# A sample stage's loads, its ring of buffers and its first output tiles rearranged in a hybrid decoder step

## The diff under test

At the end of the prompt's mixers, ScalarE's queue asks for the states and for the values of sequence 0. Keys of sequence 1 on and values of sequence 1 on share one ring of three buffers, in the order in which they are used; the keys of 2 and the values of 1 are asked for before the stage waits for the mixers' stores. The work on the states stands one sequence earlier. The output weight is loaded in quarters from the middle of the stage on and is split into its parts there. Transposes and products of output tiles 0 and 1 stand between the halves of sequences 5, 6 and 7, tile 2 is transposed and tiles 2 and 3 are blended in the stage, and `project_out` starts its products at tile 2. Several buffers have new places, the blend works in place, and the scratch space for software DMA is set to 8192 bytes.

```diff
+K0_AT, V0_AT, C0_AT = 12288, 22656, 28288
+B_AT, A_AT, SMALL_AT, C_AT, LAST_AT = 32512, 37632, 42752, 46464, 52480
...
+                if g + 1 == T.count:
+                    act.wait_ge(s["scores"], T.count)
+                    for a in range(3):
+                        act.wait_ge(v_ready[a], NCH)
+                    for h in range(MH):
+                        act.dma_start(K.Cs[:].rearrange("p (b h) c -> p b h c", h=MH)[:, :, h, 0:MD],
+                                      K.ins["state_C"][:, h].rearrange("b d e -> d b e")).then_inc(K.C_in, 16)
+                    load_window(act, K.v_first, K.ins["cache_v"], 0, K.v_first_in)
...
+    def products(self, pe, t, e, out):
+        cols, p = slice(512 * e, 512 * e + 512), t % 2
 
         def split(k):
-            if e == 0 and k % 2 == 0:
+            if t == e == 0 and k % 2 == 0:
                 pe.wait_ge(self.w_lo_ready[k // 2], 1)
 
         if e == 0:
-            pe.wait_ge(self.lo_ready, 1)
-        split_products(self.K.nc, bank[4 + e][:],
-                       [(self.mT_hi[:, 0, k], self.mT_lo[:, 0, k], self.w_hi[:, k, cols], self.w_lo[:, k, cols])
-                        for k in range(KC)], self.prod_mm, split, part=part)
+            pe.wait_ge(self.lo_ready, t + 1)
+        if t:
+            pe.wait_ge(self.added, 2 * t + e - 1)
+        split_products(self.K.nc, out, [(self.mT_hi[:, p, k], self.mT_lo[:, p, k], self.w_hi[:, k, cols], self.w_lo[:, k, cols])
+                                        for k in range(KC)], self.prod_mm, split)
+
+    def add(self, dve, t, e, out):
+        x = self.xt[t % 3]
+        if e == 0:
+            dve.wait_ge(self.x_in[t % 3], 16 * (t // 3) + 16)
+        dve.wait_ge(self.prod_mm, 2 * t + e + 1)
+        self.K.nc.vector.tensor_tensor(x[:, 512 * e:512 * e + 512], x[:, 512 * e:512 * e + 512], out, ALU.add).then_inc(self.added, 1)
...
-        for b in range(DEC_B + 1):
-            if b:
-                order += [("p", b - 1, i) for i in range(4)]
+        for b in range(DEC_B):
+            if b in (5, 6):
+                order += [("m", b - 5, e) for e in range(2)]
+            order += [("p", b, i) for i in range(4)]
+        order += [("m", 2, e) for e in range(2)]
...
+class Ring:
+
+    HOMES = 3
+
+    def __init__(self):
+        order = [("k", 1), ("k", 2)]
+        for b in range(1, DEC_B):
+            order.append(("v", b))
+            if b + 2 < DEC_B:
+                order.append(("k", b + 2))
+        self.order = order
+        self.place = {g: n for n, g in enumerate(order)}
+        self.landing, counts = {}, [0] * self.HOMES
+        for n, (kind, b) in enumerate(order):
+            counts[n % self.HOMES] += 16 if kind == "k" else 32
+            self.landing[kind, b] = counts[n % self.HOMES]
+
+    def home(self, kind, b):
+        return self.place[kind, b] % self.HOMES
+
+    def before(self, kind, b):
+        n = self.place[kind, b] - self.HOMES
+        return self.order[n] if n >= 0 else None
...
+            def used(kind, b):
+                if kind == "k":
+                    sp.wait_ge(s["scores"], 4 * b + 3)
+                else:
+                    sp.wait_ge(s["summed"], b + 1)
+
+            def load(kind, b):
+                if R.before(kind, b):
+                    used(*R.before(kind, b))
+                landed = ring_in[R.home(kind, b)]
+                if kind == "k":
+                    load_keys(sp, kin(b), K.ins["cache_kt"], b, landed)
+                else:
+                    load_window(sp, vin(b), K.ins["cache_v"], b, landed)
+
             sp.dma_start(vnew[:], K.proj[VK, S0:S0 + NS, :]).then_inc(s["vnew_in"], 16)
-            load_v(0)
+            load("k", 2)
+            load("v", 1)
+            mixers_stored(sp)
             for kind, name in ((KK, "k"), (VK, "v")):
                 sp.dma_start(K.o[f"win_{name}_sample"][0].rearrange("b s h d -> b s (h d)")[:, WB - DEC_T:WB, :],
                              K.proj[kind, S0:S0 + NS, :].rearrange("(b t) c -> b t c", b=DEC_B)).then_inc(s["rows_out"], 16)
-            for b in range(DEC_B - 1):
-                if b + 2 < DEC_B:
-                    sp.wait_ge(s["scores"], 4 * b + 3)
-                    load_k(b + 2)
-                if b == 5:
-                    sp.wait_ge(s["fin"], 16 * 3)
-                    sp.wait_ge(s["C_out"], 16 * MH)
-                    sp.wait_ge(K.state_out, 16)
-                    O.load(sp, 0)
-                    O.load_w(sp, 0)
-                if b:
-                    sp.wait_ge(s["summed"], b)
-                load_v(b + 1)
-                if b == 5:
-                    for q in range(1, 4):
-                        O.load_w(sp, q)
-                    O.load(sp, 1)
-                if b == 4:
-                    sp.wait_ge(s["hb_ready"], 1)
-                    sp.dma_start(K.mix[S0:S0 + NS, AW:D], obs[:]).then_inc(s["fin"], 16)
-                    sp.wait_ge(s["n_rows"], 1)
-                    sp.dma_start(K.o["n_sample"][0].rearrange("b h d -> (b h) d"), n32[:]).then_inc(s["fin"], 16)
-                    sp.dma_start(K.o["n_prompt"][0, 0], qs[0:MH, 0:MD]).then_inc(s["fin"], 16)
-            sp.wait_ge(s["summed"], DEC_B - 1)
-            for t in range(3):
-                O.load_x(sp, t)
+            load("k", 3)
+            load("v", 2)
+            load("k", 4)
+            load("v", 3)
+            sp.wait_ge(s["hb_ready"], 1)
+            sp.dma_start(K.mix[S0:S0 + NS, AW:D], obs[:]).then_inc(s["fin"], 16)
+            sp.wait_ge(s["n_rows"], 1)
+            sp.dma_start(K.o["n_sample"][0].rearrange("b h d -> (b h) d"), n32[:]).then_inc(s["fin"], 16)
+            sp.dma_start(K.o["n_prompt"][0, 0], qs[0:MH, 0:MD]).then_inc(s["fin"], 16)
+            used("v", 0)
+            O.load_w(sp, 1)
+            O.load_w(sp, 2)
+            load("k", 5)
+            sp.wait_ge(s["fin"], 16 * 3)
+            O.load_w(sp, 0)
+            sp.wait_ge(s["C_out"], 16 * MH)
+            O.load_w(sp, 3)
+            O.load(sp, 0)
+            load("v", 4)
+            O.load_x(sp, 0)
+            load("k", 6)
+            sp.wait_ge(K.state_out, 16)
+            O.load(sp, 1)
+            load("v", 5)
+            O.load_x(sp, 1)
+            load("k", 7)
+            load("v", 6)
+            load("v", 7)
...
-            pool.wait_ge(s["scores"], 3)
-            for h in range(MH):
-                pool.dma_start(by_head[:, :, h, 0:MD], K.ins["state_C"][:, h].rearrange("b d e -> d b e")).then_inc(s["C_in"], 16)
+            mixers_stored(pool)
...
-            pool.wait_ge(s["scores"], 4 * 6 + 3)
-            for q in range(2):
+            pool.wait_ge(s["hb_ready"], 1)
+            for q in (1, 0):
...
+            for b in range(1, DEC_B):
+                if b in (6, 7):
+                    hi(b - 6)
                 probs(b - 1)
                 exps(b)
-                if b == 3:
+                if b == 2:
                     act.wait_ge(s["own"], MEAN_SQUARE)
                     own.link(A(sm[:, 3], sm[:, 2], ACT.Ln))
                     own.link(A(sm[:, 4], sm[:, 3], ACT.Exp, scale=-0.5))
-            O.exp(act, 0)
+                if b == 5:
+                    act.wait_ge(s["C_new"], 12)
+                    O.round(act, 2)
+                    O.round(act, 3)
+                if b in (5, 6):
+                    O.exp(act, b - 5)
             probs(DEC_B - 1)
-            O.round(act, 2)
-            O.hi_first(act, 0, bank)
-            O.exp(act, 1)
-            O.round(act, 3)
-            O.hi_first(act, 1, bank)
             O.exp(act, 2)
+            hi(2)
+            O.exp(act, 3)
...
+            second_half(2)
+            first_half(4)
             second_half(3)
-            O.chain = Chain(dve, O.own)
-
-            def first_weights():
-                O.shift(dve, O.chain, 0)
-                O.combine(dve, O.chain, 0)
-
-            for b in range(5, DEC_B):
-                first_half(b)
-                second_half(b - 1, first_weights if b == DEC_B - 1 else None)
-            def first_tile():
-                O.lo_first(dve, 0, bank)
-                O.rest(dve, v, 2)
-                O.shift(dve, O.chain, 1)
-                O.rest(dve, v, 3)
-                O.combine(dve, O.chain, 1)
-                O.lo_first(dve, 1, bank)
-                O.shift(dve, O.chain, 2)
-                O.combine(dve, O.chain, 2)
-
-            second_half(DEC_B - 1, first_tile)
+            first_half(5)
+            second_half(4)
+            O.rest(dve, v, 2)
+            O.rest(dve, v, 3)
+            blended(0)
+            first_half(6)
+            lo(0)
+            second_half(5)
+            blended(1)
+            first_half(7)
+            lo(1)
+            second_half(6)
+            for e in range(2):
+                O.add(dve, 0, e, bank[OP[e]][:])
+
+            def last_tiles():
+                blended(2)
+                O.add(dve, 1, 0, bank[OP[0]][:])
+                lo(2)
```

(147 more changed lines are left out.)

126 lines of the change are left out of this document (50 added, 76 removed).

## The computation

```python
def dilated_attention_sample(q, kc, vc):                  # per window / dilation of DILATED
    idx = W + ti[:, None] - dil * j[None, :]
    s = jnp.einsum('bthd,btjhd->bthj', q, kc[:, idx])
    p = jnp.exp(s - mx); den = jnp.sum(p, axis=-1)
    o = jnp.einsum('bthj,btjhd->bthd', p, vc[:, idx])
    outs.append(o / den[..., None]); lses.append(mx[..., 0] + jnp.log(den))
    return combine_by_denominator(outs, lses)

def mixer_block(h, pos, past, ...):
    att = dilated_attention_prompt(qa, ka, va)            # prompt
    att = dilated_attention_sample(qa, kc, vc)            # samples, kc, vc = cache + new rows
    hb, C1, n1, m1 = mlstm_chunkwise(qb, kb, vb, ig, lf, C0, n0, m0, chunk)
    mix = jnp.concatenate([att, hb], axis=-1)
    return jnp.einsum('btc,cd->btd', mix, w_out), ...
# then: x = x + mixer_block(rms_norm(x)); x = x + mlp(rms_norm(x)); rms_norm
```

## Baseline

| | us |
|---|---|
| median of 3 runs | 2768.32 |
| lowest, highest | 2767.07, 2768.46 |
| profiled execution, its own time | 2770.26 |
| its span in the trace | 2768.4 |
| TensorE busy in the span | 2615.6 (94%) |
| VectorE busy in the span | 1780.3 (64%) |
| ScalarE busy in the span | 1045.1 (38%) |
| GpSimd busy in the span | 685.4 (25%) |

### One profiled run, no edit

One profiled execution on the slowest core, in us unless ns is written; L12 is line 12 of the kernel. 1 busy time (PEld: TensorE's weight loads), 2 busy tenths in 40 slices (PEclk: granted clock), 3 DMA queues, 4 the chain that ended last, 5 costly groups with the idle time before them and its releaser, 6 DMA issues. The chain is left out here.

```text
span 2768.4 us, 44506 instructions
## 1 busy us (share of the span) xinstructions
PE 2615.6 (94%) x16803; PEld 2209.4 (80%) x16803; DVE 1780.3 (64%) x3800; ACT 1045.1 (38%) x1927; POOL 685.4 (25%) x585
## 2 busy tenths in 40 slices
PE   7999999999899996779989999899999999999997
PEld 6888788878777784558867888799998888778886
DVE  6722566332688884467667766765555677887778
ACT  4312333010566773123355555555553112221113
POOL 1167212120255453121210000100002333333232
PEclk9999999999999998889999999999999999999999
DMA  4367543264455547967846877778859777887672
GB/s 186 140 213 271 192 149 128 96 207 142 131 173 160 157 160 261 373 249 274 309 139 228 273 266 266 263 256 302 299 199 351 271 252 243 274 300 237 217 263 88
DMA packets 341548, 620.08 MB, mean 224 GB/s; under 512 B 38303, under 2 KB 241187, under 8 KB 327638
## 3 DMA queue, kind: packets, MB, share of 16 engines
q1 hardware_dynamic: 271980, 521.85, 54.5%
q10 hardware_dynamic: 68218, 91.38, 9.2%
q0 software_dynamic: 1152, 4.19, 0.4%
HBM read 446.84 MB, written 237.61 MB: 247 GB/s over the span
## 5 line engine op out<-in xcount | busy, mean ns | idle before, releaser
L3551 DVE TENSOR_TENSOR mlp_acc<-mlp_acc,bank 128x512 f32<-128x512 f32 x440 | 298.5, 684 | 141.4 <-PE bank L2839 135.7
L2837 PE MATMUL bank<-mlp_wd,mlp_u_hi 128*128 128x512 f32 x896 | 350.4, 391 | 8.8 <-DVE mlp_acc L3551 5.1
L2838 PE MATMUL bank<-mlp_wd,mlp_u_hi 128*128 128x512 f32 x896 | 349.2, 390 | 0.0
L2839 PE MATMUL bank<-mlp_wd,mlp_u_lo 128*128 128x512 f32 x896 | 349.2, 390 | 0.0
L3320 ACT ACTIVATE mlp_u_hi<-mlp_u_raw 128x768 fp32r<-128x768 f32 x126 | 113.1, 946 | 446.6 <-POOL mlp_u_raw L3188 446.2
L2837 PE MATMUL bank<-mlp_h_hi,mlp_wu_hi 128*128 128x272 f32 x896 | 259.2, 289 | 9.3 <-DVE mlp_h_lo L3409 4.8
L2838 PE MATMUL bank<-mlp_h_lo,mlp_wu_hi 128*128 128x272 f32 x896 | 258.8, 289 | 0.0
L2839 PE MATMUL bank<-mlp_h_hi,mlp_wu_lo 128*128 128x272 f32 x896 | 258.0, 288 | 0.0
L292 PE MATMUL p_bank<-p_w_hi,p_hT_hi 128*128 128x512 f32 x640 | 250.4, 391 | 7.8 <-DVE p_stage L836 7.8
L294 PE MATMUL p_bank<-p_w_hi,p_hT_lo 128*128 128x512 f32 x640 | 249.1, 389 | 0.0
L293 PE MATMUL p_bank<-p_w_lo,p_hT_hi 128*128 128x512 f32 x640 | 249.1, 389 | 0.0
(11 more groups left out here) (444 smaller groups left out, 5935.4 us busy)
## 6 DMA issues: line engine op xcount, KB each, us to landing
mlp_wd<-wd SPq DMA_DIRECT2D x31, 2048.0 KB, 8.3
mlp_wd<-wd SPq DMA_DIRECT2D x32, 1536.0 KB, 7.4
mlp_u_raw<-u SPq DMA_DIRECT2D x256, 128.0 KB, 2.4
out_win_k_sample<-in_cache_k SPq DMA_DIRECT2D x48, 680.0 KB, 8.2
out_win_v_sample<-in_cache_v SPq DMA_DIRECT2D x48, 680.0 KB, 8.9
mlp_wu_raw<-in_w_up SPq DMA_DIRECT2D x31, 1024.0 KB, 6.2
p_w_raw<-in_w_tok SPq DMA_DIRECT2D x10, 2048.0 KB
wd<-mlp_un_hi SPq DMA_DIRECT2D x21, 896.0 KB, 4.4
```

Of the source, the lines that this page charges most:

```text
L2837: nc.tensor.matmul(out, ah, bh, start=fresh and k == 0, stop=False, skip_group_check=not fresh)
L2838: nc.tensor.matmul(out, ah, bl, start=False, stop=False, skip_group_check=not fresh)
L2839: ins = nc.tensor.matmul(out, al, bh, start=False, stop=k == n - 1, skip_group_check=not fresh)
L3551: v.tensor_tensor(a, a, b[:], ALU.add).then_inc(summed, 1)
```

## A guess before measuring

The sample stage was taken as bound by its transfers, DMA engines 0.96 busy. Terms: 12 + 12.7 - 6 - 1 = about 18 us faster, so 2750 us, between 2738 and 2764 us; faster 0.88.

## On the chip

New time over old: 1.0072, so slower.

| | before | after |
|---|---|---|
| median, us | 2768.03 (4 runs) | 2788.46 (4 runs) |
| lowest to highest, us | 2767.07 to 2768.46 | 2784.36 to 2790.18 |
| ratio to before, 95% interval | | 1.0072 [1.0055, 1.0090] |
| profiled execution's own time, its span, us | 2770.26, 2768.4 | 2784.36, 2782.5 |

The change made the kernel 0.72% slower, 20 us by the medians; the forecast was 18 us faster. The rest up to 20 us is in no trace.

What follows compares the result with a forecast made beforehand.

Steps and rivals of the forecast that it cites:

- 3 us off TensorE's tail: Sample stage, behind the last value load: tile 0 has left the tail and tile 1's weight is already split, about 3 us.
- the 1 us for ScalarE's issues: End of the mixers: ScalarE issues the early loads ahead of its last copies, 1 us given back.
- Filling the idle transfer time: Just before and in the sample stage: early loads fill 4.2 and 4.9 us of idle transfer time, 9 us gained.
- One more tile is done where TensorE idles: Output stage to sample stage: one more tile is done inside the stage, where TensorE idles, 12.7 us off.
- The hole in the output stage: Output stage's opening, 3.7 us idle in 14: grows by 6 us with only half a product ahead of the norm transposes.
- The strongest way to the other side: Ring of three and in-order queue open transfer gaps: thirteen loads at 2.5 us cost 32 us, giving 2783 us; slower 0.07.

## Looking back

### Why the prediction was wrong

The forecast was 18 us faster, from a stage end 12 us earlier (9 us of idle transfer time filled, 3 us off TensorE's tail), a tile of 12.7 us moved out of the output stage, less 6 us for a longer hole at that stage's opening and 1 us for ScalarE's issues. Measured: 0.72% slower, ratio 1.0072 [1.0055, 1.0090].

**The main cause: the 4.5 MB of early loads hold up the transfers that ScalarE has to issue at the end of the mixers.** The sample stage's first TensorE instruction came at 1085.1 us in place of 1072.3; counted from the mixers' last four probability transposes the way there grew from 13.0 to 26.5 us, 13.6 us more, where the two profiled spans differ by 14.1. Counted from the same point, ScalarE's last copy in the mixers came 7.8 us later, the five small loads behind it took 6.6 us longer to issue, and the stage began 1.4 us after the last of them (2.1 us before the change). The same 1.4 us stand there in all kernels with early loads that leave these five on ScalarE. The way took 11.4 and 13.0 us without early loads, 16.0 with the 2.5 MB of values alone early, 22.6 and 22.8 with all 4.5 MB asked for by GpSimd, 25.6 to 26.5 with all of them asked for by ScalarE. It is not in proportion to the bytes (the values are over half of them and brought 3.0 us), and whether bytes or packets set it was not separated.

**The step that failed first is the 1 us for ScalarE's issues.** Two of six issues took 5.64 and 3.50 us, ScalarE's last copy in the mixers had to wait until all six were out, and the four small loads right behind it held ScalarE for 8.8 us in place of 2.75. I had priced an issue as if the queues were empty, and had not looked at what else at the mixers' end goes through them. By the Trainium skill, Perfetto Trace Analysis, section "DMA Instruction — HWDGE (DVE, Sync)", a sequencer is free for its next instruction only once all descriptors of its transfer are generated; the traces agree, with ScalarE idle 10.9 us ahead of that copy. But a free ScalarE would not have been enough: with GpSimd issuing the early loads the way was still 22.8 us, as one of the four small loads then took 11.5 us to issue, and with the small loads ahead of them too, the mixers' last store of 256 KB took 19.5 us to land and ScalarE waited 15.7 us for it. The Trainium skill, DMA: Bandwidth & Descriptors, section "Issuing engines are not separate DMA queues", says that transfers of all issuing engines interleave on the same 16 DMA engines, and here the small loads' landing went from 4.2 us to 10.0 and 16.3; it also calls the issue time usually small beside the transfer, which did not hold here: one load of 512 KB took 5.64 us to issue, and 512 KB at the 382 GB/s that the sample stage reached before the change are by my estimate 1.4 us of transfer.

**Filling the idle transfer time: half right, and read from the wrong stretch.** I had counted 4.2 us of free transfer time in the 8 us ahead of the stage. The early loads were issued before that, from 1059.3 us on, where the kernel before has its DMA engines 0.96 busy, and 4.5 MB are by my estimate some 12 us of transfer at 382 GB/s: most of them could only delay what stood beside them, and the forecast had no term for that. The stretch of the stage up to its last values did carry 9.2 us less of transfer (113.4 us of DMA busy against 122.6 over its first 126 and 127.7 us). But the ring of three opened a gap: the values of sequence 2 were asked for at 1117.3 us, when the scores of sequence 2 had freed their buffer, and the DMA engines stood 0.30 busy from 1104 to 1118 us, 9.8 us idle. Idle time in the stretch went from 5.1 to 12.6 us, so it got only 1.7 us shorter. With these values in a place of their own the stage was 3.7 us shorter, but with two other repairs beside it, it was not (154.4 us).

**"One more tile is done where TensorE idles": wrong place.** The idle was early in the stage, the tiles are late. From 1187 to 1233.8 us TensorE was busy 44.4 of 46.8 us and the transfers 0.53: the products of tiles 0 and 1 stand in a stretch that TensorE bounds. The part behind the transfers took 29.3 us against 25.6, where I had forecast 3 us less. In sum the sample stage took 155.3 us against 153.3 and ended 14.7 us later, where 12 us earlier was forecast.

**The hole in the output stage: 6 us forecast, 12 measured.** With one tile less the stage took 211.8 us against 211.9. The 3.7 us of idle that I started from are the wait of 4.0 us at the barrier ahead of the stage's first product; it grew to 6.5 us. New in the stage are 7.2 us of waiting for the first tile's norm and 2.4 us for ScalarE's copy of it. The 7.2 us are there because the second norm's gain is asked for behind the eight stores of the samples' attention and only half a product stands ahead of it: with the gain as the first transfer they were 1.8 us, the stage took 205.9 us and the kernel went from 1.0072 to 1.0046. All idle time of TensorE in the stage went from 9.1 to 17.4 us. Its busy time fell by 8.4 us only (202.8 to 194.4) where I had counted 12.7 for the tile. Behind the first new wait the eight norm transposes took 1.97 us in place of 1.07, behind the second the first eight matmuls started 0.43 us apart in place of 0.23, and the stage's granted clock was 0.94 against 0.98; and the tile's own eight norm transposes, about 1 us, which the 12.7 contained, are still done in this stage.

**The strongest way to the other side was named, but as the wrong mechanism.** I had put 32 us on gaps of the ring, 2.5 us on each of thirteen loads; two of those thirteen wait for no earlier load, and the largest gap was 3.7 us by the experiment that closes it. The 2783 us of that way are near the measured 2788 by luck.

**What the early loads buy.** They are not a mistake by themselves. Taken out, the stage started in time and then took 176.3 us, since TensorE waited 20.1 us for the states behind 7.5 MB of keys and values; the kernel's ratio to the one before was 1.0097. With only the values early the stage took 177.6 us, so its gain comes from the states. The change puts TensorE's product with the states ahead of the first sequence's values, one sequence earlier than before, so it needs the states early, and it pays for that in the mixers. Closing the ring's gap did not help there (174.6 us). With three repairs at once (early loads by GpSimd, one buffer more, the gain first) it came to 1.0028 [1.0017, 1.0040]. Not tried: the states alone early, the states as the first transfer of the stage, or the small loads in fewer packets. The scratch space of 8192 bytes for software DMA is in all changed kernels and was not tried alone; GpSimd's issues of the states took 0.9 us each with either size. So it stays open whether the new order of work can be faster than the old.

### What to carry to other kernels

Bytes loaded ahead of a barrier are free only if nothing small that the barrier or the next stage waits for is in the queues with them: list the small loads and the last stores of that stretch first, take the price of an issue from a row with full queues, not with empty ones, and read how busy the DMA engines are at the moment at which the new loads will be issued. A load that is small in bytes can be large in packets. Work moved "into idle time" has to land in the very stretch where the bounding engine idles; read the busy share of TensorE and of the DMA engines there, not over the stage. When a stage loses work at its front, look at what its first result waits for, here a 512 KB gain behind eight stores.

### What the runs showed of the hardware

- Issuing a 512 KB load of 512-byte rows took 0.41 us as the first of four and 5.64 us as the third, with 2.5 MB of keys already under way; ScalarE, which issued it, started none of its own work between 1060.8 us and the issue of the last of its six early loads at 1072.1.
- Four loads of 16 KB took 2.75 us to issue with half-idle DMA engines, 8.8 us behind 4.5 MB of loads from the same engine's queue, and 13.6 us behind 4.5 MB from another engine's, 11.5 of them in one issue. With a fifth of 16 KB they are some 2,190 packets.
- On ScalarE's queue 2 MB of states in rows of 512 bytes were 4,160 packets, 2.5 MB of values 288.
- The same six early loads took GpSimd 4.8 us to issue (4 x 0.93 and 2 x 0.56 us) at the same point of the mixers, where ScalarE took 12.7 us.
- A 256 KB store of the mixers' results took up to 19.5 us to land behind loads, against 3.3 us for the same store in the kernel before.
